# Latent-attention queries: plain and exchanged rotary rows from one product of 128 weight columns, in four banks in turn

**Profiler page.** How to read it: one execution, slowest core, us unless ns; L and a number is a source line. 1 busy time by engine, 2 the same in 40 slices (tenths; PEclk the granted TensorE clock), 3 DMA queues, 4 the chain that set the end, 5 groups by cost and what they waited for, 6 DMA issues and landing times. The chain is left out here.

```text
span 3358.2 us, 46957 instructions
## 1 busy us (share of the span) xinstructions
PE 3036.5 (90%) x17482; PEld 2612.4 (78%) x17482; DVE 1522.2 (45%) x2701; ACT 996.5 (30%) x2006; POOL 467.6 (14%) x525
## 2 busy tenths in 40 slices
PE   7999999989699999999869885697887999999997
PEld 4567457668599999999757575475777999999995
DVE  1024346443554352535523788452345444535444
ACT  1113233331521120202223567564224202202022
POOL 0000001100211111111010000574102111111110
PEclk8998889999799999999979998898898999999998
DMA  8430000010011111111020233101201111111111
GB/s 320 141 112 1 19 1 1 7 38 25 32 44 44 51 38 51 43 51 35 29 84 19 82 126 92 33 1 39 96 19 38 42 46 51 41 53 36 54 39 59
DMA packets 49787, 178.81 MB, mean 53 GB/s; under 512 B 5641, under 2 KB 12329, under 8 KB 44489
## 3 DMA queue, kind: packets, MB, share of 16 engines
q1 hardware_dynamic: 46880, 171.14, 15.4%
q10 hardware_dynamic: 2760, 5.70, 0.7%
HBM read 163.31 MB, written 13.51 MB: 53 GB/s over the span
## 5 line engine op out<-in xcount | busy, mean ns | idle before, releaser
L566 PE MATMUL ps<-t_hh,t_wh 128*128 128x352 f32 x2112 | 683.3, 324 | 66.8 <-DVE t_wlo L655 66.8
L566 PE MATMUL ps<-t_hl,t_wh 128*128 128x352 f32 x2112 | 678.8, 321 | 0.0
L566 PE MATMUL ps<-t_hh,t_wlo 128*128 128x352 f32 x2112 | 678.2, 321 | 0.0
L655 DVE TENSOR_TENSOR t_wlo<-t_wraw,t_wh 128x1024 fp32r<-128x1024 f32 (+2 forms) x152 | 164.7, 1085 | 792.6 <-POOL t_wh L543 792.0
L566 PEld LDWEIGHTS ps<-t_hh,t_wh 128*128 128x128 f32 x2112 | 397.7, 188 | 67.9 <-DVE t_wlo L655 67.9
L635 ACT ACTIVATE t_u<-ps 128x352 f32<-128x352 f32 (+1 forms) x352 | 124.3, 390 | 947.8 <-PE ps L566 886.5
L566 PEld LDWEIGHTS ps<-t_hl,t_wh 128*128 128x128 f32 x2112 | 398.3, 189 | 0.0
L566 PEld LDWEIGHTS ps<-t_hh,t_wlo 128*128 128x128 f32 x2112 | 397.4, 188 | 0.0
L566 PE MATMUL ps<-t_sh,t_wh 128*128 128x352 f32 x1056 | 341.3, 323 | 2.2 <-DVE t_xT L726 1.7
L566 PE MATMUL ps<-t_sl,t_wh 128*128 128x352 f32 x1056 | 340.9, 323 | 0.0
L566 PE MATMUL ps<-t_sh,t_wlo 128*128 128x352 f32 x1056 | 340.9, 323 | 0.0
(11 more groups left out here) (272 smaller groups left out, 4926.2 us busy)
## 6 DMA issues: line engine op xcount, KB each, us to landing
t_wraw<-in_wfi SPq DMA_DIRECT2D x88, 512.0 KB, 3.6
t_wada<-in_wada SPq DMA_DIRECT2D x32, 1024.0 KB, 6.4
t_bdsa<-in_wada SPq DMA_DIRECT2D x32, 512.0 KB, 5.0
t_wraw<-in_wfo SPq DMA_DIRECT2D x32, 384.0 KB, 3.1
t_wraw<-in_wfo SPq DMA_DIRECT2D x32, 320.0 KB, 2.9
t_bdsa<-in_wo SPq DMA_DIRECT2D x15, 512.0 KB, 5.1
t_xT<-in_xT SPq DMA_DIRECT2D x1, 4224.0 KB, 20.2
x_scratch<-t_xT SPq DMA_DIRECT2D x1, 4224.0 KB, 17.2
```

Source lines behind the costliest of these rows:

```text
L566: mm = nc.tensor.matmul(ps[:, bank, 0:NT], w[:, b, k], x[:, slots[k], cols], start=k == n == 0, stop=k == total - 1 and n == 2)
L655: nc.vector.tensor_tensor(wlo[:, b, 0:k], raw[:, b, 0:k], wh[:, b, 0:k].bitcast(F32), ALU.subtract) \
```

**Old kernel.**

| what | value |
|---|---|
| time, median of 3 runs | 3354.37 us (3353.22 to 3363.24) |
| profiled execution, own time | 3360.26 us |
| its span in the trace | 3358.2 us |
| granted TensorE clock, mean over the span | 0.943 |
| TensorE matmul busy | 3036.5 us (90%) |
| TensorE weight load busy | 2612.4 us (78%) |
| VectorE busy | 1522.2 us (45%) |
| ScalarE busy | 996.5 us (30%) |
| GpSimd busy | 467.6 us (14%) |

**Task.**

```python
def apply_rope(x, pos):
    ...
    x1, x2 = xf[..., :half], xf[..., half:]
    return jnp.concatenate([x1 * cos - x2 * sin, x1 * sin + x2 * cos], -1).astype(x.dtype)

def mix_even(h, pos, past, past_len, i, W):
    ...
    qa = (rms_norm(cq, W['g_q_lora'][i]) @ W['w_uq'][i]).reshape(B, T, MLA_HEADS, MLA_NOPE + MLA_ROPE)
    qa = jnp.concatenate([qa[..., :MLA_NOPE], apply_rope(qa[..., MLA_NOPE:], pos)], axis=-1)
    ...
    kv = (lat_all @ W['w_ukv'][i]).reshape(B, L, MLA_HEADS, MLA_NOPE + MLA_V)
```

**Change tried.** A query unit writes all 128 output rows with one product of 128 weight columns (two steps over the 256 input channels) into one bank: rows 0 to 63 plain, 64 to 95 rotary, 96 to 127 exchanged. Before, it made 96 rows in one bank and the 32 exchanged rows, on partitions 64 to 95, in another, with two steps each. The queries now go round four banks, one unit each, and TensorE waits for the unit four back in place of the one two back. VectorE reads the exchanged rows from partitions 96 to 127 and still writes its product to partitions 64 to 95.

```diff
             def query(n):
                 h, t = divmod(n, NTOK)
                 cols = slice(t * NT, (t + 1) * NT)
-                if n >= 2:
-                    pe.wait_ge(S["q_moved"], n - 1)
-                    pe.wait_ge(S["q_rot"], n - 1)
-                for j, (r, w0, w1) in enumerate(((slice(0, 96), 0, 96), (R, 96, 128))):
-                    for k in range(2):
-                        mm = nc.tensor.matmul(ps[r, 2 * (n % 2) + j, 0:NT], wq[:, k, h, w0:w1], cq[:, k, cols],
-                                              start=k == 0, stop=k == 1)
+                if n >= 4:
+                    pe.wait_ge(S["q_moved"], n - 3)
+                    pe.wait_ge(S["q_rot"], n - 3)
+                for k in range(2):
+                    mm = nc.tensor.matmul(ps[:, n % 4, 0:NT], wq[:, k, h], cq[:, k, cols], start=k == 0, stop=k == 1)
                 mm.then_inc(S["q_ready"], 1)
...
-                nc.scalar.activation(q[0:64, h, t * NT:(t + 1) * NT], ps[0:64, 2 * (n % 2), 0:NT], ACT.Copy) \
+                nc.scalar.activation(q[0:64, h, t * NT:(t + 1) * NT], ps[0:64, n % 4, 0:NT], ACT.Copy) \
                     .then_inc(S["q_moved"], 1)
...
-                nc.vector.tensor_tensor(rot[R, 0], ps[R, 2 * (n % 2), 0:NT], rope[R, 0, cols], ALU.mult)
-                chain.link(nc.vector.tensor_tensor(rot[R, 1], ps[R, 2 * (n % 2) + 1, 0:NT], rope[R, 1, cols], ALU.mult))
+                nc.vector.tensor_tensor(rot[R, 0], ps[R, n % 4, 0:NT], rope[R, 0, cols], ALU.mult)
+                chain.link(nc.vector.tensor_tensor(rot[R, 1], ps[96:P, n % 4, 0:NT], rope[R, 1, cols], ALU.mult))
```

**After the run.** Faster: a run takes 1.0% less time than it did.

| what | before | after |
|---|---|---|
| time, median (lowest to highest) | 3355.45 us (3353.22 to 3363.24) | 3322.62 us (3320.20 to 3327.07) |
| ratio, 95% interval | | 0.9898 (0.9881 to 0.9915) |
| span of the profiled execution | 3358.2 us | 3325.0 us |
| granted clock, mean | 0.943 | 0.941 |
| matmul busy | 3036.5 us | 3005.8 us |

The account below looks back on a forecast made before the run. TensorE was taken to bound the changed stage: 1.33 us saved in each of 24 units gives 31.8 us, so 3354.4 - 32 = 3322 us, range 3314 to 3333.

Parts of the forecast that it names:

- TensorE as the bound: Stage from 378 to 420 us: TensorE's matmuls busy all 42.00 us, VectorE 17.52, ScalarE 11.93; TensorE sets the stage's end.
- 0.33 us a pass: Query units: each of eight matmul instructions costs 0.33 us; four fewer save 1.33 us a unit, 31.8 us over 24.
- Wider weight loads costing 1 to 3 us, fewer changes of width giving as much back: Query products: wider loads could cost 1 to 3 us in all; fewer changes of weight width could return as much.
- The first unit at half clock adding nothing: First query unit, at half clock: the climb lasts as long as before, so it adds nothing to the gain.
- The four banks free of effect: Query banks: the four banks remove waits that bound nothing.
- VectorE reading partitions 96 to 127 at no cost: VectorE's rotary work: the operand on partitions 96 to 127 should take the same 0.52 us.
- Nothing behind the stage takes the gain back: After the block: no transfer would now come late, so the saving should reach the kernel's end, 3322 us.
- The rival, a clock that takes the gain back: Attention behind the stage: clock held at 0.75 for 120 us more returns about 40 us, kernel 3362 us; chance of slower 0.02.

**Why the prediction was right, with one term priced by the wrong rule.**

The prediction said: TensorE bounds the up-projection of the latent attention; four of eight matmul passes (matmul instructions in the trace) go from each of 24 query units, one per head and column tile; each pass costs 0.33 us; nothing behind the stage takes the 32 us back. Forecast 3322 us, measured 3322.62, against 3355.45 before (ratio 0.9898, 0.9881 to 0.9915).

**The main cause: TensorE streams each query tile of 352 columns half as often, in a stage that it bounds.** From the first query matmul to the first copy of the attention the stage fell from 90.40 to 58.28 us, 32.1 us; before, the matmuls were busy for 89.01 us of it. With the second product alone put back, at 128 weight columns, the stage took 86.7 us and the kernel 3355.24 us, not measurably different from before: 28.4 us of the stage's 32.1 are the streaming of that product (24 times four passes of 0.295 us are 28.3). It was there only to bring 32 exchanged rows to another bank, and a pass costs its 352 moving columns whether it loads 32 weight columns or 128: loads of 32 columns followed each other by 0.29 us before, and four passes with 128 took 1.18 us after.

**TensorE as the bound: right.** Its matmuls were busy for 35.00 of 35 us with the keys and 17.00 of 17 with the values after the change. VectorE's wait for the query products shrank from 60.4 to 25.9 us but did not vanish.

**0.33 us a pass: the step that missed.** The prediction divided the query's 2.65 us by eight passes and took the result for the cost of a pass, on the ground that all eight move the same 352 columns. A pass costs 0.295 us (four in 1.18 us, next to values of 128 columns), and the rest came from changes of weight width. The old unit went 96, 32, 64 columns and back; the new one goes 128, 64 and back with a key, and stays at 128 with a value. So the gain was not 1.33 us in every unit, from one query's first matmul to the next one's, but 1.28 with a key (3.66 to 2.38) and 1.50 with a value (3.54 to 2.04). 16 x 1.28 + 8 x 1.50 = 32.5 us, beside the forecast 31.8. That the sum came out so close is luck: the overpriced passes hold 24 x 0.15 = 3.6 us too much, and the widths gave back 3.7. The runs price the widths directly: two products of 128 columns took 3.7 us less over the stage than the old 96 and 32, and widening the key products from 64 to 128 columns cut the unit by 0.34 us and the stage by 4.5, to 53.8 us (kernel 3314.35 us, ratio to before 0.9876, 0.9859 to 0.9892).

The Trainium skill says, on the page "TensorEngine Tiling (Array Packing)", Key Properties, that changing the tiling mode drains the TensorE, and lists column widths of 128, 64 and 32 as modes. The trace agrees as far as its rows go: between 128 and 64 columns the next weight load starts only with its own matmul (both at 403.58 us), and between equal widths 0.29 us ahead of it; the draining itself has no row. In the kernel before, the units with values (96, 32, 128 columns) took 0.31 us more than with two 128-column products, which fits two changes, with 96 columns running in the mode of 128: the load of 96 after 128 columns started 0.43 us ahead of its matmul (451.48 and 451.91 us). No run tried 96 columns by themselves. The price of a change is not one constant: in the units with keys, the same edit took out one change of three and gave only 0.09 us. Why stays open.

**Wider weight loads costing 1 to 3 us, fewer changes of width giving as much back: only the second came.** Loads grew from 159 ns in the median (96 and 32 columns mixed) to 190 ns, but between equal widths they hide under the matmuls: four passes with 128 columns took 1.18 us. Fewer changes of width gave 3.7 us over the stage, a little above that range, and the 0.33 us a pass already held them.

**The first unit at half clock adding nothing: right.** From the first query's first matmul to the second's it fell from 5.59 to 4.24 us, 1.35 us, beside 1.28 in the later units with a key.

**The four banks free of effect: right.** With two banks in turn the stage took 58.0 us against 58.3, and the kernel 3324.75 us (ratio to before 0.9906, 0.9889 to 0.9922). TensorE's matmuls waited once in that stage, for the weights' transfer ahead of the first product. A unit's rows were moved 3.6 us after its first matmul, and two of the shortest periods are 4.08 us, so little is to spare.

**VectorE reading partitions 96 to 127 at no cost: nearly.** The product of the exchanged rows took 529 ns in place of 511, and it now starts 0.54 us behind the first rotary product of VectorE, where it started 0.45 behind before. TensorE's period, 2.04 us at the least, covers VectorE's sum of about 1.6.

**Nothing behind the stage takes the gain back: right in the traces compared.** Behind the stage the kernel before took 2894.12 us and the changed one 2894.97.

**The rival, a clock that takes the gain back: not seen in the change's own trace, smaller where it came.** It was priced at 40 us, for an attention held at 0.75 for 120 us more (120 us at 0.75 lose 30 us of full clock; 40 need 160 us). In two of the five profiled executions the half clock at the attention's start lasted longer and cost about 10.6 us (173.8 and 173.6 us against 163.2): with the key products widened, and with the queries in two banks, whose stage is as long as that of the changed kernel. In the trace of the change itself the attention took 162.8 us. The two kernels that show it have one query product a unit, as the changed kernel has, and neither of the two traces with two products shows it; five traces neither show nor exclude a tie to the change. Other launches of the kernel with widened keys took 3312.12 to 3315.81 us where the profiled one took 3331.52, so it can hardly be there each time. What decides it was not tried.

**What to carry to other kernels.**

When TensorE is the bound, a product that only brings a few more rows of the same moving data is as dear as a full one: put the rows into the unused weight columns, and let the reading engine take them from other partitions. Before dividing a stretch by its passes, look at a stretch where neighbouring products have equal weight width; if the figures differ, changes of width may be in the sum. A narrow product between wide ones may be made faster by loading columns that nobody reads, if the output rows are free; here that gave 0.34 us a unit.

**What the runs showed of the hardware.**

- A change between 128 and 64 weight columns and back costs 0.34 us a unit at full clock, about 0.17 us each on average: the period of 2.38 us became 2.04 when the 64-column product was given 128 columns. The first weight load behind such a change starts with its matmul, not 0.29 us ahead of it. A load of 96 columns behind 128 starts 0.43 us ahead, as between equal widths.
- An f32 product of 352 columns is two matmul instructions of 0.295 us, 1.18 us for two products. At 2.4 GHz that is 4 x 352 columns' time for one product (1408 cycles are 0.587 us, against 0.59). By the Trainium skill, "FP8 and Floating Point Precision", TensorE Precision Notes, true FP32 takes four passes through the array (of which two would be one matmul instruction of the trace); the trace agrees with the four.
- The granted clock at the start of the same attention code stayed at its lower level longer in two of five traces, 0.50 in the second 20 us where the kernel before had 0.76, and the attention took some 10.6 us more. One of the two, with the queries in two banks, had a stage ahead of it of 58.0 us, nearly that of a trace that does not show it (58.3).
